# Two rows of the gating stage built by VectorE and a trip through HBM, and a silu ring of four

## The chip, the cores and the metric

The kernel runs on all 8 cores of one Trainium2 chip, one sample of the batch on each, with no traffic between cores. The time is that of the slowest core in microseconds (us) on the device; of several runs the median counts.

## What is computed

One block of a diffusion backbone, depth 1: 2048 tokens of width 1024 and 256 context tokens for each sample. A normalization with a shift and a scale from a conditioning vector feeds one wide input projection; a retention branch with 4 heads and a gating branch work on its columns, and a merge and an output projection follow. What the change touches:

```
u   = gelu(u)                                     # (N, 1024)
v_g = layer_norm(gelu(v_g), ln_g, ln_b)           # over the 1024 columns
vc  = v_g in chunks of 128 tokens and 8 groups of 128 columns
mixed = einsum('gpq,bcqgd->bcpgd', ws, vc) + bs   # ws (8, 128, 128), bs (8, 128)
y_b = u * mixed * silu(z_b)
merged = sigmoid(g_a) * (y_a @ w_proj_a) + sigmoid(g_b) * (y_b @ w_proj_b)
x = x + gt_x * (merged @ w_out)                   # gt_x (1024): the output gate of the sample
out = rms_norm(x, final_norm_g)
```

`layer_norm` ends with `* ln_g + ln_b`. Since `ws` works on the tokens of a chunk and `ln_b` on the columns, the part of `ln_b` is an additive term, `ln_b[column] * sum over q of ws[g, p, q]`. The kernel calls that term together with `bs` `bias2`: one 128x128 block (columns x tokens) for each group.

## The kernel before

All tiles have 128 partitions. After the start come four heads; each has a backward pass over 16 chunks and a forward pass, and the next head's projections are woven into the forward pass by hand. In the last head the projection of `u` (L664) is woven in instead. Every engine's order of work is written out by hand, and engines wait for each other by counted semaphores (`wait_ge`, `then_inc`). The rest runs in four stages.

- **The gating projection** (`pe_gate`, its first loop; the matmuls are recorded at the line of the helper `group`, L353, with `wV`). 16 token tiles; a tile is 2 groups of 8 matmuls into two PSUM banks, and alternate tiles use alternate bank pairs. ScalarE puts a GELU on the two halves (L1076, L1077), VectorE takes their statistics (L1391, L1392) and joins them (L1396), GpSimd makes the factor and the offset of the normalization in three short operations (L1612 to L1618), and ScalarE writes the normalized tile `vln` (L1083). TensorE needs the banks of tile t - 2 empty (`vg_act`).
- **The rows.** In front of tile 10 TensorE runs `pe_rows`: eight f32 matmuls (L723, two pieces each in the records) multiply `ln_b`, broadcast to 128 partitions (`lnbb`), with `wsT32` and give the offset rows in two PSUM banks; eight more (L730) multiply a matrix of ones with eight diagonal matrices that hold the output gate `gcol`, and so lay the gate out as a row on every partition. The diagonals come from VectorE after tile 7 (L1400), from an identity that SP loads (`id32`). After tile 11 VectorE adds `bs` to the first (L1406, `bias2`) and copies the second to `gtb` (L1411). SP loads `wsT32`, `lnbb`, `bsb` and `id32` at L1693 to L1697 when the last retention block is done, and goes on to the loads of `w_out` (L1702) only when the row matmuls are done (L1698).
- **The second projection** (`pe_gate`, its second loop; matmuls at L353 with `wZ`). 32 steps n, a step being one group g and one block of 512 tokens. TensorE runs 8 matmuls for `z_b` into one of four banks and 4 short ones (L771) that mix `vln` over tokens into another of four. ScalarE takes the silu of `z_b` into `szb` (L1089), GpSimd multiplies it with `u` in place (L1626), VectorE turns the mix into `mxb` with `ln_g` and `bias2` (L1420), and one step later multiplies the two into `y_b` (L1429). `szb` and `mxb` have two buffers each. These waits set the pace:

```
if n >= 4: pe.wait_ge(zb_act.sem, zb_act[n - 4])     # TensorE: bank emptied by silu n-4
if n >= 4: pe.wait_ge(mix_done.sem, mix_done[n - 4]) # TensorE: bank emptied by L1420 of n-4
if n >= 2: act.wait_ge(yb_done.sem, yb_done[n - 2])  # ScalarE: szb buffer free
```

- **The merge and the output projection** (`pe_merge`). 32 steps of 4 groups of 8 matmuls, then 16 token tiles of 16 matmuls. GpSimd multiplies the rows of `w_out` with `gtb` (L1644) during the merge; step 0 needs the last silus and products of the stage before.

The gate `gcol` itself is computed in head 0's backward pass (L1153), as eight columns of 128 partitions.

Of the kernel before, what the change touches and what calls it, by code (L numbers as in the profile page):

```python
# [6 lines left out]
F32 = mybir.dt.float32  # L7
BF16 = mybir.dt.bfloat16
AF = mybir.ActivationFunctionType
ALU = mybir.AluOpType  # L10
# [43 lines left out]
def build():  # L54
# [9 lines left out]
    colv_d = dram_in("colv", [128, 72])  # L64
    fg_d = dram_in("fg", [1, D])
    lnb_d = dram_in("lnb", [1, D])
    bs_d = dram_in("bs", [1, 8 * 128])
    ropec_d = dram_in("ropec", [128, 2, 64])
    ident_d = dram_in("ident", [128, 128])
    wsT_d = dram_in("wsT", [128, 8, 128])  # L70
    wh_d = dram_in("wh", [H, 128, 4, 8, 256])
    wB_d = dram_in("wB", [3, 128, 8, D])
    w4_d = dram_in("w4", [8, 128, 4, 8, 128])
    wout_d = dram_in("wout", [128, 8, D])
    y_d = nc.dram_tensor("y", [N, D], F32, kind="ExternalOutput").ap()
# [11 lines left out]
    colv = m.take("colv", [128, 72], F32)  # L87
# [88 lines left out]
    lnbb = m.take("lnbb", [128, D], F32)  # L176
    wsT32 = m.take("wsT32", [128, 8, 128], F32)
    wsT = m.take("wsT", [128, 8, 128], BF16)
    m = Cursor(nc, misc_at)
    bsb = m.take("bsb", [128, 8, 128], F32)  # L180
    bias2 = m.take("bias2", [128, 8, 128], F32)
    szb = [m.take(f"szb{i}", [128, 512], F32) for i in range(2)]
# [4 lines left out]
    m = Cursor(nc, wst_at)  # L187
    id32 = m.take("id32", [128, 128], F32)
    ones = m.take("ones", [128, 128], F32)
    diag = m.take("diag", [128, 8, 128], F32)  # L190
# [59 lines left out]
    d_c3 = ev("d_c3", range(4), 16)  # L250
# [64 lines left out]
    ones_set = ev("ones_set", [0])  # L315
    diag_done = ev("diag_done", [0])
    gt_mm = ev("gt_mm", range(2))
    gtb_done = ev("gtb_done", range(2))
    b2_mm = ev("b2_mm", range(2))
    b2_done = ev("b2_done", range(2))  # L320
# [395 lines left out]
    def pe_rows(pe):  # L716

        pe.wait_ge(d_c3.sem, d_c3[3])
        pe.wait_ge(yn_done.sem, yn_done[H - 1, NT - 1])
        for half in range(2):  # L720
            for gi in range(4):
                g = half * 4 + gi
                last = pe.matmul(ps[4 + half][:, gi * 128:(gi + 1) * 128], lnbb[:, g * 128:(g + 1) * 128],  # L723
                                 wsT32[:, g, :], start=True, stop=True)
            last.then_inc(b2_mm.sem, 1)
        pe.wait_ge(diag_done.sem, diag_done[0])
        pe.wait_ge(ones_set.sem, ones_set[0])
        for half in range(2):
            for j in range(4):
                last = pe.matmul(ps[6 + half][:, j * 128:(j + 1) * 128], ones[:], diag[:, half * 4 + j, :],  # L730
                                 start=True, stop=True)
            last.then_inc(gt_mm.sem, 1)

    def pe_gate(pe):
# [330 lines left out]
    def act_gate(act):  # L1065
# [316 lines left out]
    def dve_gate(dve):  # L1382
# [3 lines left out]
        for tt in range(NT):  # L1386
# [10 lines left out]
            if tt == 7:  # L1397
                dve.wait_ge(d_c3.sem, d_c3[3])
                for j in range(8):
                    last = dve.tensor_scalar(out=diag[:, j, :], in0=id32[:], scalar1=gcol[:, j:j + 1], scalar2=None,  # L1400
                                             op0=ALU.mult)
                last.then_inc(diag_done.sem, 1)
            if tt == 11:
                for half in range(2):
                    dve.wait_ge(b2_mm.sem, b2_mm[half])
                    dve.tensor_tensor(out=bias2[:, half * 4:(half + 1) * 4, :],  # L1406
                                      in0=ps[4 + half][:].rearrange("p (a b) -> p a b", a=4),
                                      in1=bsb[:, half * 4:(half + 1) * 4, :], op=ALU.add).then_inc(b2_done.sem, 1)
                for half in range(2):
                    dve.wait_ge(gt_mm.sem, gt_mm[half])  # L1410
                    dve.tensor_copy(out=gtb[:, half * 512:(half + 1) * 512],  # L1411
                                    in_=ps[6 + half][:]).then_inc(gtb_done.sem, 1)
        dve.wait_ge(b2_done.sem, b2_done[1])
        for n in range(33):
# [10 lines left out]
            if n >= 1:  # L1425
                g, tb = divmod(n - 1, 4)
                dve.wait_ge(mix_done.sem, mix_done[n - 1])
                dve.wait_ge(uz_done.sem, uz_done[n - 1])
                dve.tensor_tensor(out=ybt(g, slice(tb * 512, (tb + 1) * 512)), in0=mxb[(n - 1) % 2][:],  # L1429
                                  in1=szb[(n - 1) % 2][:], op=ALU.mult).then_inc(yb_done.sem, 1)  # L1430
# [169 lines left out]
    def pool_gate(pool):  # L1600
# [3 lines left out]
        pool.memset(ones[:], 1.0).then_inc(ones_set.sem, 1)  # L1604
# [18 lines left out]
        for n in steps32:  # L1623
            g, tb = divmod(n, 4)
            pool.wait_ge(zb_act.sem, zb_act[n])
            pool.tensor_tensor(out=szb[n % 2][:], in0=szb[n % 2][:], in1=ybt(g, slice(tb * 512, (tb + 1) * 512)),  # L1626
                               op=ALU.mult).then_inc(uz_done.sem, 1)

    def pool_merge(pool):
# [3 lines left out]
        for n in steps32:  # L1633
# [7 lines left out]
            if tb in (1, 3) and dtile < 4:  # L1641
                pc = 2 * dtile + tb // 2
                pool.wait_ge(d_wst[pc % 2].sem, d_wst[pc % 2][pc])
# [40 lines left out]
    def sp_forward(sp, h, b):  # L1684
        if b > 0:
            sp_ytr(sp, h, b - 1)
        sp_ktr(sp, h + 1, b)

    def sp_rest(sp):
        for b in blocks:  # L1690
            sp_ytr(sp, H - 1, b)
        sp.wait_ge(ya_done.sem, ya_done[H - 1, 3])
        sp.dma_start(out=wsT32[:], in_=wsT_d).then_inc(d_c3.sem, 16)  # L1693
        sp.dma_start(out=lnbb[:], in_=lnb_d.partition_broadcast(128)).then_inc(d_c3.sem, 16)
        sp.dma_start(out=bsb[:].rearrange("p a b -> p (a b)"),
                     in_=bs_d.partition_broadcast(128)).then_inc(d_c3.sem, 16)
        sp.dma_start(out=id32[:], in_=ident_d).then_inc(d_c3.sem, 16)  # L1697
        sp.wait_ge(gt_mm.sem, gt_mm[1])  # L1698
# [87 lines left out]
def _prepare(inputs):  # L1786
# [8 lines left out]
    colv = np.zeros((128, 72), f32)  # L1795
# [12 lines left out]
    colv[:, 68:72] = g["ret_decay_bwd"][0][None, :]  # L1808
    shared["colv"] = colv
    shared["fg"] = np.ascontiguousarray(g["final_norm_g"][None, :])  # L1810
    shared["lnb"] = np.ascontiguousarray(g["mlp_ln_b"][0][None, :])
    shared["bs"] = np.ascontiguousarray(g["mlp_bs"][0].reshape(1, 8 * 128))
    shared["ropec"] = ropec
    shared["ident"] = np.eye(128, dtype=f32)
# [33 lines left out]
```

## Time and profile before

| what | value |
|---|---|
| time, median of 3 runs | 831.13 us |
| lowest of the 3 | 830.03 us |
| span of the profiled execution, slowest core | 829.9 us |
| spans of the 8 cores in it | 826.5 to 829.9 us |

The span runs from the first to the last instruction of a core; the profiled execution has no other time of its own, and its span lies 0.1 us under the lowest run and 1.2 us under the median. In the rows below a group of columns in brackets is the idle time of the engine ahead of the row, and who ended it. PE is TensorE, DVE VectorE, ACT ScalarE, POOL GpSimd and SP the engine that issues most loads; a "q" behind the name is the engine's queue for DMAs.

### The profile page before, as it was taken

The page shows a single profiled execution, that of the slowest core. Times are in us where ns is not written, and L with a number is a line of the kernel's source. Part 1 is how long each engine was busy: PE and PEld are TensorE (multiplying, and loading weights), DVE is VectorE, ACT ScalarE, POOL GpSimd, SP SyncE. Part 2 cuts the span into 40 slices and gives each one's busy share as a digit, 9 for nine tenths or more (in the row PEclk, how much of TensorE's full clock was granted, in tenths as well). Part 3 has the DMA queues.
Part 4 walks back from the last instruction along what each step waited for, and adds up shares of the span by engine and source line. Part 5 has one row for each costly group of instructions (what it writes and reads, how often), then busy time and mean ns, then how long its engine had stood idle before and what let it go on. Part 6 is the DMA issues. An engine that isn't in the chain of part 4 may idle for free.

```text
span 829.9 us, 14932 instructions; the slowest of 8 cores (826.5 to 829.9 us)
## 1 busy us (share of the span) xinstructions
PE 783.1 (94%) x4672; PEld 428.0 (52%) x4672; DVE 441.9 (53%) x749; ACT 412.1 (50%) x886; POOL 329.2 (40%) x416
## 2 busy tenths in 40 slices
PE   0388999999999999999999999999999999999997
PEld 0255656675766667555544544444444444444443
DVE  0447768777887778753525458871111111111676
ACT  5677576767768775876546552231111111111444
POOL 2224526743763567156613246654343322211000
PEclk9999999999999999999999999999999999999999
DMA  8998572225215212653072141000433122210496
GB/s 173 208 237 174 99 115 44 39 49 92 40 40 91 51 28 52 115 102 28 13 152 55 52 74 30 1 26 26 102 77 78 74 51 51 51 51 1 185 291 235
DMA packets 49788, 71.66 MB, mean 86 GB/s; under 512 B 36272, under 2 KB 36528, under 8 KB 48304
## 3 DMA queue, kind: packets, MB, share of 16 engines
q0 software_dynamic: 5760, 29.62, 21.0%
q1 hardware_dynamic: 43808, 40.82, 18.0%
q8 instruction: 40, 0.66, 0.3%
q14 instruction: 36, 0.29, 0.1%
q10 hardware_dynamic: 144, 0.26, 0.1%
HBM read 83.54 MB, written 8.39 MB: 111 GB/s over the span
## 4 chain that ended last, share of the span: by engine, by line
PE 87%; ACT 6%; issue 2%; DMA 2%; DVE 2%; ACTq 0%; SPq 0%; DVEq 0%
PE ps L353 59%; PE ps L523 10%; PE ps L664 7%; PE ps L566 5%; ACT sb_junk L821 2%; PE ps L630 2%; PE ps L583 1%; DMA sb_xs<-x 1%; DMA sb_ropec<-ropec 1%; PE ps L465 1%; PE ps L771 1%; DVE sb_xb L1138 0%; ACT sb_rope L958 0%; PE ps L444 0%; ACT sb_Tb L903 0%
## 5 line engine op out<-in xcount | busy, mean ns | idle before, releaser
L353 PE MATMUL ps<-sb_hxT,sb_w4s 128*128 128x512 bf16 x512 | 115.7, 379 | 0.1
L1436 DVE TENSOR_TENSOR sb_sga<-ps,sb_sga 128x512 f32<-128x512 f32 x32 | 22.1, 692 | 174.5 <-ACT sb_sgb L1099 174.5
L1098 ACT ACTIVATE sb_sga<-ps 128x512 f32<-128x512 f32 x32 | 19.1, 597 | 178.2 <-PE ps L353 178.2
L1636 POOL TENSOR_TENSOR sb_mT<-sb_sga,sb_sgb 128x512 bf16<-128x512 f32 x32 | 40.5, 1265 | 154.6 <-DVE sb_sgb L1437 154.6
L523 PE MATMUL ps<-sb_hxT,sb_wh 128*128 128x512 bf16 x384 | 89.7, 379 | 0.0
L353 PEld LDWEIGHTS ps<-sb_hxT,sb_w4s 128*128 128x128 bf16 x512 | 50.0, 98 | 60.4 <-issue 0.2
L1500 POOL TENSOR_TENSOR sb_qfb<-sb_q,sb_qdec 128x256 bf16<-128x256 bf16 x64 | 43.0, 672 | 80.0 <-DVE sb_kS L1229 58.8
L1486 POOL TENSOR_TENSOR sb_k<-sb_rtmp 128x512 bf16<-128x512 f32 x32 | 41.3, 1311 | 72.2 <-DVE sb_rtmp L1191 72.2
L566 PE MATMUL ps<-sb_hxT,sb_wh 128*128 128x512 bf16 x256 | 64.4, 379 | 0.0
L353 PE MATMUL ps<-sb_wh,sb_hxT 128*128 128x256 bf16 x512 | 62.4, 277 | 0.0
L353 PE MATMUL ps<-sb_hxT,sb_wZ 128*128 128x512 bf16 x256 | 60.4, 379 | 1.1 <-ACT sb_szb L1089 0.3
L353 PE MATMUL ps<-sb_yaT,sb_w4s 128*128 128x512 bf16 x256 | 60.5, 379 | 0.0
L664 PE MATMUL ps<-sb_hxT,sb_wU 128*128 128x512 bf16 x256 | 58.5, 379 | 0.0
L1253 DVE SCALAR_TENSOR_TENSOR sb_S<-sb_S,sb_gC,ps 128x512 f32<-128x512 f32 x60 | 44.6, 744 | 25.0 <-PE ps L630 24.4
L523 PEld LDWEIGHTS ps<-sb_hxT,sb_wh 128*128 128x128 bf16 x384 | 37.6, 98 | 36.3
L1240 DVE SCALAR_TENSOR_TENSOR sb_S<-sb_S,sb_gC,ps 128x512 f32<-128x512 f32 x60 | 44.9, 748 | 21.5 <-PE ps L583 11.2
L353 PEld LDWEIGHTS ps<-sb_wh,sb_hxT 128*128 128x128 bf16 x512 | 50.9, 100 | 9.7
L353 PE MATMUL ps<-sb_wV,sb_hxT 128*128 128x512 bf16 x256 | 55.6, 379 | 0.0
L353 PE MATMUL ps<-sb_woutb,sb_mT 128*128 128x512 bf16 x256 | 55.4, 379 | 0.0
L903 ACT ACTIVATE sb_Tb<-sb_S 128x512 bf16<-128x512 f32 x64 | 39.6, 628 | 13.3 <-DVE sb_S L1240 9.0
L1190 DVE TENSOR_TENSOR sb_rtmp<-ps,sb_rope 128x512 f32<-128x512 f32 x64 | 43.8, 684 | 4.4 <-PE ps L444 2.2
L926 ACT ACTIVATE sb_Sf<-sb_S 128x512 bf16<-128x512 f32 x64 | 39.9, 624 | 11.7 <-DVE sb_S L1253 11.6
(169 smaller groups left out, 1438.5 us busy)
## 6 DMA issues: line engine op xcount, KB each, us to landing
sb_xs<-x SPq DMA_DIRECT2D x32, 512.0 KB, 9.9
sb_wh<-wh POOLq DMA_DIRECT2D x16, 512.0 KB, 9.3
sb_w4s<-w POOLq DMA_DIRECT2D x8, 1024.0 KB, 9.3
y<-sb_xs SPq DMA_DIRECT2D x15, 512.0 KB, 4.2
sb_wm<-wm POOLq DMA_DIRECT2D x12, 512.0 KB, 12.8
sb_wst<-wout SPq DMA_DIRECT2D x8, 512.0 KB, 4.4
sb_wU<-wB POOLq DMA_DIRECT2D x1, 2048.0 KB, 15.5
sb_wV<-wB POOLq DMA_DIRECT2D x1, 2048.0 KB, 15.3
```

The source lines that it names most:

```text
L353: last = pe.matmul(out, l, r, start=(i == 0), stop=(i == len(pairs) - 1))
L523: last = pe.matmul(ps[bank][:], wh[:, w, kt, half * 128:(half + 1) * 128], hxT[:, kt, b * 512:(b + 1) * 512], start=(kt == 0), stop=(kt == 7))
L566: last = pe.matmul(ps[zn % 4][:], wh[:, 3, kt, dt * 128:(dt + 1) * 128], hxT[:, kt, tb * 512:(tb + 1) * 512], start=(kt == 0), stop=(kt == 7))
L664: last = pe.matmul(ps[n % 4][:], wU[:, kt, g * 128:(g + 1) * 128], hxT[:, kt, tb * 512:(tb + 1) * 512], start=(kt == 0), stop=(kt == 7))
L903: act.activation(out=Tb[:, c, :, :], in_=S32[:, 1, cur, :, :], func=AF.Copy).then_inc(tb_done.sem, 1)
L926: act.activation(out=Sf[c % 2][:], in_=S32[:, 0, c % 2, :, :], func=AF.Copy).then_inc(sf_done.sem, 1)
L1190: dve.tensor_tensor(out=rt[:, 0, :], in0=ps[bank][:], in1=(cs, sn)[f], op=ALU.mult)
L1240: dve.scalar_tensor_tensor(out=S32[:, 1, 1 - cur, :, :], in0=S32[:, 1, cur, :, :], scalar=gC[:, 4 + h:5 + h], in1=ps[6 + (c + 1) % 2][:].r ...
L1253: dve.scalar_tensor_tensor(out=S32[:, 0, 1 - cur, :, :], in0=S32[:, 0, cur, :, :], scalar=gC[:, h:h + 1], in1=ps[6][:].rearrange("p (a b) ...
L1486: pool.tensor_tensor(out=dst[:, f, :], in0=rt[:, 0, :], in1=rt[:, 1, :], op=(ALU.subtract, ALU.add)[f]).then_inc(rope_add.sem, 1)
L1500: pool.tensor_tensor(out=qfb[c % 3][:, 0, :, :], in0=q, in1=qdec[:, h, 0, :].unsqueeze(1).broadcast_to([128, 2, 128]), op=ALU.mult)
L1636: pool.tensor_tensor(out=mT[:, dtile, tb * 512:(tb + 1) * 512], in0=sga[n % 2][:], in1=sgb[n % 2][:], op=ALU.add).then_inc(m_done.sem, 1)
```

## The change

- The f32 row matmuls (`pe_rows`), the diagonals, the identity, the matrix of ones and the two results' copies out of PSUM go. TensorE's waits for them in steps 2 and 3 of the second projection become waits for work of the last head.
- The offset row: SP loads `ws` in its other layout (`wsn`, 128 tokens p x 8 x 128), VectorE sums it over q after tile 2 into `wsum` (128 x 8), SP stores that to a row in HBM and reads it back broadcast to 128 partitions (`wrow`). After tile 9 VectorE makes `bias2` with eight multiply-adds, with `ln_b` as a column of `colv`, which grows from 72 to 80 columns.
- The gate row: SP stores `gcol` to another row in HBM, behind its transposes for the first block in head 0's forward pass, and reads it back into `gtb` in the last stage's batch of loads. GpSimd waits for it before its first product with `w_out`.
- `szb` has four buffers, and moves to the place that `wsn` and `wrow` had; so silu 0 waits for `bias2`, and silu n from 4 on for the product of n - 4.

```diff
-    def pe_rows(pe):
...
     def pe_gate(pe):
...
-            if tt == 10:
-                pe_rows(pe)
...
-            elif n >= 2:
-                pe.wait_ge(b2_done.sem, b2_done[n - 2])
+            elif n == 2:
+                pe.wait_ge(yn_done.sem, yn_done[H - 1, NT - 1])
...
-            elif n >= 2:
-                pe.wait_ge(gtb_done.sem, gtb_done[n - 2])
+            elif n == 2:
+                pe.wait_ge(sf_next.sem, sf_next[H - 1, NT - 2])
+            elif n == 3:
+                pe.wait_ge(pt_done.sem, pt_done[H - 1, 3])
...
     def act_gate(act):
...
             act.wait_ge(zb_mm.sem, zb_mm[n])
-            if n >= 2:
-                act.wait_ge(yb_done.sem, yb_done[n - 2])
-            act.activation(out=szb[n % 2][:], in_=ps[zb_bank(n)][:], func=AF.Silu).then_inc(zb_act.sem, 1)
+            if n == 0:
+                act.wait_ge(b2_done.sem, b2_done[0])
+            elif n >= 4:
+                act.wait_ge(yb_done.sem, yb_done[n - 4])
+            act.activation(out=szb[n % 4][:], in_=ps[zb_bank(n)][:], func=AF.Silu).then_inc(zb_act.sem, 1)
...
     def dve_gate(dve):
...
-            if tt == 7:
-                dve.wait_ge(d_c3.sem, d_c3[3])
-                for j in range(8):
-                    last = dve.tensor_scalar(out=diag[:, j, :], in0=id32[:], scalar1=gcol[:, j:j + 1], scalar2=None,
-                                             op0=ALU.mult)
-                last.then_inc(diag_done.sem, 1)
-            if tt == 11:
...
+            if tt == 2:
+                dve.wait_ge(d_wsn.sem, d_wsn[0])
+                dve.reduce_sum(out=wsum[:], in_=wsn[:], axis=mybir.AxisListType.X).then_inc(wsum_done.sem, 1)
+            if tt == 9:
+                dve.wait_ge(d_wrow.sem, d_wrow[0])
+                dve.wait_ge(d_bsb.sem, d_bsb[0])
+                for g in range(8):
+                    last = dve.scalar_tensor_tensor(out=bias2[:, g, :], in0=wrow[:, g, :],
+                                                    scalar=colv[:, 72 + g:73 + g], in1=bsb[:, g, :],
+                                                    op0=ALU.mult, op1=ALU.add)
+                last.then_inc(b2_done.sem, 1)
...
     def sp_forward(sp, h, b):
...
+        if h == 0 and b == 0:
+            sp.wait_ge(ab_done.sem, ab_done[11])
+            sp.dma_start(out=row_d[0].rearrange("(g p) -> p g", p=128), in_=gcol[:],
+                         allow_slow_non_contiguous=True).then_inc(d_gtw.sem, 16)
...
     def sp_rest(sp):
...
-        sp.dma_start(out=wsT32[:], in_=wsT_d).then_inc(d_c3.sem, 16)
-        sp.dma_start(out=lnbb[:], in_=lnb_d.partition_broadcast(128)).then_inc(d_c3.sem, 16)
+        sp.dma_start(out=wsn[:], in_=ws_d).then_inc(d_wsn.sem, 16)
         sp.dma_start(out=bsb[:].rearrange("p a b -> p (a b)"),
-                     in_=bs_d.partition_broadcast(128)).then_inc(d_c3.sem, 16)
-        sp.dma_start(out=id32[:], in_=ident_d).then_inc(d_c3.sem, 16)
-        sp.wait_ge(gt_mm.sem, gt_mm[1])
+                     in_=bs_d.partition_broadcast(128)).then_inc(d_bsb.sem, 16)
+        sp.wait_ge(d_gtw.sem, d_gtw[0])
+        sp.dma_start(out=gtb[:], in_=row_d[0:1, :].partition_broadcast(128)).then_inc(d_gtb.sem, 16)
+        sp.wait_ge(wsum_done.sem, wsum_done[0])
+        sp.dma_start(out=row_d[1].rearrange("(g p) -> p g", p=128), in_=wsum[:],
+                     allow_slow_non_contiguous=True).then_inc(d_wsw.sem, 16)
+        sp.wait_ge(d_wsw.sem, d_wsw[0])
+        sp.dma_start(out=wrow[:].rearrange("p a b -> p (a b)"),
+                     in_=row_d[1:2, :].partition_broadcast(128)).then_inc(d_wrow.sem, 16)
```

GpSimd's and VectorE's uses of `szb` go by n % 4 too, and GpSimd's `memset` of the ones goes.

## Rows read from the trace of the kernel before

**Rows 1.** The page: the chain that ended last, share of the span by engine.
```profile
PE 87%; ACT 6%; issue 2%; DMA 2%; DVE 2%; ACTq 0%; SPq 0%; DVEq 0%
```

**Rows 2.** The chain in order of time, 423 to 490 us: start, us, what.
```profile
423.01 34.53 PE ps L353 x160
457.54 1.78 PE ps L723 x16
459.32 1.79 PE ps L730 x16
...
487.94 1.28 ACT L1089
```

**Rows 3.** The chain in order of time, 489 to 512 us.
```profile
489.98 1.89 PE ps L353 x8
491.86 0.22 PE ps L771 x4
492.09 1.73 PE ps L353 x8
...
501.84 0.07 issue
501.90 1.89 PE ps L353 x8
...
506.04 1.89 PE ps L353 x8
```

**Rows 4.** The waits in 489 to 548 us: total us, times, longest.
```profile
ACT sb_szb L1089 <- DVE sb_ybA L1429: 24.0, 16, 2.6
```

**Rows 5.** The chain in order of time, the whole span.
```profile
547.37 272.99 PE ps L353 x1264
```

**Rows 6.** The timeline of the gating projection: start, us, engine, what, idle before.
```profile
436.29 0.21 DVE L1396 BATCH_NORM_AGGREGATE sb_lmv<-sb_lst 128x2 f32<-128x12 f32 x1 [0.17 <-DVE sb_lst L1392]
...
453.68 1.64 DVE L1400 TENSOR_SCALAR sb_diag<-sb_id,sb_gcol 128x128 f32<-128x128 f32 x8
...
457.75 0.60 ACT L1076 ACTIVATE sb_g<-ps 128x512 f32<-128x512 f32 x1 [0.91 <-PE ps L353]
...
459.00 0.69 DVE L1391 BATCH_NORM_STATS2 sb_lst<-sb_g 128x6 f32<-128x512 f32 x1 [1.79 <-ACT sb_g L1077]
...
460.46 0.21 DVE L1396 BATCH_NORM_AGGREGATE sb_lmv<-sb_lst 128x2 f32<-128x12 f32 x1 [0.17 <-DVE sb_lst L1392]
```

**Rows 7.** The timeline of the second projection, from 501.5 us.
```profile
501.17 0.75 DVE L1420 SCALAR_TENSOR_TENSOR sb_mxb<-ps,sb_colv,sb_bias 128x512 f32<-128x512 f32 x1
...
501.84 0.68 DVE L1429 TENSOR_TENSOR sb_ybA<-sb_mxb,sb_szb 128x512 bf16<-128x512 f32 x1
...
503.65 1.56 DVE L1429 TENSOR_TENSOR sb_ybA<-sb_mxb,sb_szb 128x512 bf16<-128x512 f32 x1 [0.27 <-POOL sb_szb L1626]
...
505.31 0.75 DVE L1420 SCALAR_TENSOR_TENSOR sb_mxb<-ps,sb_colv,sb_bias 128x512 f32<-128x512 f32 x1
```

**Rows 8.** DMA issues of the whole span: KB each, median us from issue to landing.
```profile
sb_lnbb<-lnb SPq DMA_DIRECT2D x1, 512.0 KB, 6.4
sb_bsb<-bs SPq DMA_DIRECT2D x1, 512.0 KB, 16.2
sb_fgb<-fg SPq DMA_DIRECT2D x1, 512.0 KB, 3.7
sb_yT<-sb_ynb SPq DMA_TRANSPOSE x16, 3.1
...
sb_id<-ident SPq DMA_DIRECT2D x1, 64.0 KB, 20.2
```

**Rows 9.** DMA queues in 140.9 to 144.5 us, around one `ynb` transpose: packets, MB.
```profile
q1 hardware_dynamic: 1056, 0.26, 37.8%
```

**Rows 10.** The timeline of SP's queue, 400 to 480 us.
```profile
422.78 0.54 SPq L1697 DMA_DIRECT2D sb_id<-ident x1
```

**Rows 11.** GpSimd's product in the second projection, ns min/median/max.
```profile
L1626 POOL TENSOR_TENSOR sb_szb<-sb_szb,sb_ybA x16: 1147/1157/1642, 490.0 to 520.0; 128x512 f32<-128x512 f32 x16
```

More of the change, by code:

```diff
@@ L63, in build @@
     wm_d = dram_in("wm", [12, 128, 2, 8, 128])
-    colv_d = dram_in("colv", [128, 72])
+    colv_d = dram_in("colv", [128, 80])
     fg_d = dram_in("fg", [1, D])
-    lnb_d = dram_in("lnb", [1, D])
     bs_d = dram_in("bs", [1, 8 * 128])
     ropec_d = dram_in("ropec", [128, 2, 64])
-    ident_d = dram_in("ident", [128, 128])
     wsT_d = dram_in("wsT", [128, 8, 128])
+    ws_d = dram_in("ws", [128, 8, 128])
     wh_d = dram_in("wh", [H, 128, 4, 8, 256])
@@ L74, in build @@
     wout_d = dram_in("wout", [128, 8, D])
+    row_d = nc.dram_tensor("rows", [2, D], F32, kind="Internal").ap()
     y_d = nc.dram_tensor("y", [N, D], F32, kind="ExternalOutput").ap()
@@ L86, in build @@
     yaT = m.take("yaT", [128, 8, N], BF16)
-    colv = m.take("colv", [128, 72], F32)
+    colv = m.take("colv", [128, 80], F32)
     acol = m.take("acol", [128, 2, 8], F32)
@@ L175, in build @@
     m = Cursor(nc, const_at)
-    lnbb = m.take("lnbb", [128, D], F32)
-    wsT32 = m.take("wsT32", [128, 8, 128], F32)
+    wsn = m.take("wsn", [128, 8, 128], F32)
+    wrow = m.take("wrow", [128, 8, 128], F32)
     wsT = m.take("wsT", [128, 8, 128], BF16)
+    m = Cursor(nc, const_at)
+    szb = [m.take(f"szb{i}", [128, 512], F32) for i in range(4)]
     m = Cursor(nc, misc_at)
@@ L181, in build @@
     bias2 = m.take("bias2", [128, 8, 128], F32)
-    szb = [m.take(f"szb{i}", [128, 512], F32) for i in range(2)]
+    wsum = m.take("wsum", [128, 8], F32)
+    m.off += 4096 - 32
     mxb = [m.take(f"mxb{i}", [128, 512], F32) for i in range(2)]
@@ L186, in build @@
     wst = [m.take(f"wst{i}", [128, D], F32) for i in range(2)]
[L187 to L190, printed above, removed]
     m = Cursor(nc, wst_at + 8192)
@@ L249, in build @@
     d_wsT = ev("d_wsT", [0], 16)
-    d_c3 = ev("d_c3", range(4), 16)
+    d_wsn = ev("d_wsn", [0], 16)
+    d_bsb = ev("d_bsb", [0], 16)
+    d_gtw = ev("d_gtw", [0], 16)
+    d_gtb = ev("d_gtb", [0], 16)
+    d_wsw = ev("d_wsw", [0], 16)
+    d_wrow = ev("d_wrow", [0], 16)
     d_w4 = [ev(f"d_w4_{i}", [t for t in range(8) if t % 2 == i], 16) for i in range(2)]
@@ L314, in build @@
     u_act = ev("u_act", steps32)
[L315 to L320, printed above, removed]
+    wsum_done = ev("wsum_done", [0])
+    b2_done = ev("b2_done", [0])
     vg_mm = ev("vg_mm", range(NT))
@@ L714, in pe_forward_last @@
             pe_o(pe, h, c)
-    def pe_rows(pe):
[L718 to L732, printed above, removed]
     def pe_gate(pe):
@@ L1396, in dve_gate @@
             dve.bn_aggr(lmv[:, t2, :], lst[:, t2, :]).then_inc(lmv_done.sem, 1)
-            if tt == 7:
-                dve.wait_ge(d_c3.sem, d_c3[3])
-                for j in range(8):
-                    last = dve.tensor_scalar(out=diag[:, j, :], in0=id32[:], scalar1=gcol[:, j:j + 1], scalar2=None,
-                                             op0=ALU.mult)
-                last.then_inc(diag_done.sem, 1)
-            if tt == 11:
[L1404 to L1413, printed above, removed]
+            if tt == 2:
[9 more added lines that the diff above has]
+                last.then_inc(b2_done.sem, 1)
+        dve.wait_ge(b2_done.sem, b2_done[0])
         for n in range(33):
@@ L1429, in dve_gate @@
                 dve.tensor_tensor(out=ybt(g, slice(tb * 512, (tb + 1) * 512)), in0=mxb[(n - 1) % 2][:],
-                                  in1=szb[(n - 1) % 2][:], op=ALU.mult).then_inc(yb_done.sem, 1)
+                                  in1=szb[(n - 1) % 4][:], op=ALU.mult).then_inc(yb_done.sem, 1)
     def dve_merge(dve):
@@ L1625, in pool_gate @@
             pool.wait_ge(zb_act.sem, zb_act[n])
-            pool.tensor_tensor(out=szb[n % 2][:], in0=szb[n % 2][:], in1=ybt(g, slice(tb * 512, (tb + 1) * 512)),
+            pool.tensor_tensor(out=szb[n % 4][:], in0=szb[n % 4][:], in1=ybt(g, slice(tb * 512, (tb + 1) * 512)),
                                op=ALU.mult).then_inc(uz_done.sem, 1)
@@ L1794, in _prepare @@
     shared["wm"] = np.ascontiguousarray(np.stack([np.stack([wmod[:, :, a], wmod[:, :, b]], axis=1) for a, b in pairs]))
-    colv = np.zeros((128, 72), f32)
+    colv = np.zeros((128, 80), f32)
     colv[:, 0:24] = _col_layout(g["b_mod"][0])
@@ L1808, in _prepare @@
     colv[:, 68:72] = g["ret_decay_bwd"][0][None, :]
+    colv[:, 72:80] = _col_layout(g["mlp_ln_b"][0])
     shared["colv"] = colv
     shared["fg"] = np.ascontiguousarray(g["final_norm_g"][None, :])
-    shared["lnb"] = np.ascontiguousarray(g["mlp_ln_b"][0][None, :])
     shared["bs"] = np.ascontiguousarray(g["mlp_bs"][0].reshape(1, 8 * 128))
     shared["ropec"] = ropec
-    shared["ident"] = np.eye(128, dtype=f32)
+    shared["ws"] = np.ascontiguousarray(g["mlp_ws"][0].transpose(1, 0, 2))
     shared["wsT"] = np.ascontiguousarray(g["mlp_ws"][0].transpose(2, 0, 1))
```

3 lines of the change are left out of this document (2 added, 1 removed).

## The prediction

> **What bounds the kernel now.** I read the page first: TensorE makes up 87% of the chain that ended last [rows 1]. Removing work from another engine can help only where TensorE waits for it. So I then followed the chain in order of time through the three stages that the change touches.
>
> In the stage of the gating projection (L353 with `wV`) the chain is one unbroken run of TensorE: 160 matmuls in 34.53 us (ten token tiles of 16, 3.45 us a tile), then the 16 pieces of L723 in 1.78 us, the 16 of L730 in 1.79 us, then the other tiles [rows 2]. The f32 row matmuls stand in line with the projection, and nothing runs beside them on that engine.
>
> In the stage of the second projection (L353 with `wZ` and L771, 32 steps) a step that doesn't wait takes 1.73 + 0.22 = 1.95 us (eight matmuls and four short ones); a step after a stop takes 1.89 + 0.22 = 2.11 us and a piece of "issue" of 0.07 us stands ahead of it [rows 3]. From 501.84 us every second step starts with such a stop; a pair takes 506.04 - 501.90 = 4.14 us where two steps without a stop take 3.90. What TensorE waits for is the bank that ScalarE's silu must empty, and ScalarE waited 24.0 us for L1429 on VectorE, 16 times [rows 4]: `szb` has two buffers, and silu n needs the product n - 2 finished.
>
> From 547.37 us the chain is TensorE for 272.99 us without a break, up to a tail of under 10 us [rows 5]. So whatever TensorE gains before 547 us reaches the end one to one.
>
> **The row matmuls leave.** Removed from the path: 1.78 + 1.79 = 3.57 us [rows 2]. Does another engine then set the pace? In tile 9 ScalarE sat idle 0.91 us before the first GELU half, waiting for TensorE, and VectorE 1.79 us before its statistics [rows 6]; both keep up with 3.45 us a tile without the pause. So I take 3.57; the bounds are 0 (the pause was needed by the engines behind) and 3.6.
>
> **What VectorE gets instead.** The sum (`reduce_sum`, 1024 elements a partition) comes after tile 2's aggregate, which ends at 436.29 + 0.21 = 436.50 us. The trace has no sum; the nearest row, the statistics of 512 elements, takes 0.69 us, two of them 1.4 us [rows 6]; from below the scaled 128x128 row of L1400, 0.28 us, can't be more than an underestimate. 1.4 us fits the 1.8 us gap. The eight multiply-adds after tile 9 are like the eight operations of L1400, which took 1.64 us together [rows 6]; at eight separate starts of 0.28 us they are 2.2 us, and at the 0.75 us of the 128x512 multiply-add [rows 7] 6.0 us. I take 2.2. They overrun the gap by 0.4 us, hidden by slack: ScalarE has 0.9 us of idle time in a tile, and TensorE needs the GELU of tile t only at tile t + 2, which is 3.45 - 1.1 = 2.3 us after that GELU ends. Together some 3.1 us. At 6.0 us the overrun is 4.2, and 1.1 us reaches the path. The removed copies and additions (L1406, L1411) gave VectorE time back there; I count nothing for it.
>
> **The way through HBM.** The sum waits for a 512 KB load that SP issues first of its batch, at about 420 us; the second of the batch before, `lnb`, landed in 6.4 us [rows 8], so it is there long before tile 2. The sum ends at about 436.50 + 1.4 = 437.9 us. The row is stored (128 x 8 numbers of four bytes, 1024 separate pieces), waited for, and read back to 128 partitions. The trace has no four-byte store. The nearest row by pieces is the transposition of `ynb`: a DMA of the same SP queue, 1056 packets, 3.1 us to landing [rows 8, 9]. From above: the slowest landing in this stretch is that of the small `ident` load, 20.2 us, because 512 KB loads and `wZ` were ahead of it [rows 8]. The bytes issued at 420 us stay nearly the same (three loads of 512 KB instead of three and a small one), so that batch is out when `ident` landed, 422.8 + 20.2 = 443.0 us [rows 8, 10]. I take 443.0 + 3.1 + 6.4 (the broadcast `lnb`) = 452.5 us for the row's arrival; the ends are 437.9 + 3.1 + 3.7 = 444.7 and 437.9 + 20.2 + 16.2 = 474.3.
>
> When is it due? VectorE reaches the new wait after tile 9's aggregate, at 460.67 us [rows 6]. Behind the waiting instruction stand the statistics of tile 10, which would start at 459.00 + 3.45 = 462.45 us without the pause. With 3.1 us of slack and 2.2 us of work, the row may land as late as 462.45 + 3.1 - 2.2 = 463.4 us. The margin is 11 us; I take no cost. At the late end the cost is 474.3 - 463.4 = 10.9 us.
>
> The Trainium skill, page "DMA: Bandwidth & Descriptors", section "Rules for kernel authors", says that a non-contiguous last dimension becomes one descriptor per element, and advises rearranging it. That speaks against the two stores; no row here prices a four-byte piece, and by the rule alone the sum stays as above unless a piece costs several times a transposition's.
>
> Other moves: the gate row's store stands behind the two transposes that SP issues for head 1's first block, after the gate has been computed (L1153) in head 0's backward pass. Behind it on SP is the `yT` transpose, which is read two blocks later, so even 20 us there delay a transfer that nobody awaits. Its read-back lands with the batch above and is needed only in the merge. The `wout` loads on SP now wait for the new rows instead of L730: due in the merge, after 547 us. The new waits of TensorE at steps 2 and 3 are for the last head, long over, and ScalarE comes to silu 0 with its table load at 487.94 us [rows 2], 3.6 us earlier without the pause, when `bias2` is long there. The wider `colv` adds 4 KB to 36 KB at the start. All nothing.
>
> **The ring of four.** Silu n now waits for the product n - 4, so the four banks empty as TensorE fills them. Step 4 still begins with a stop (the first silu waits for the table load of 1.28 us at 487.94 us [rows 2]), which leaves 2.11 + 27 x 1.95 = 54.76 us from 489.98 us to the merge [rows 3]. Now it is 547.37 - 489.98 = 57.39 us. Gain 2.6 us.
>
> Is VectorE or GpSimd then the bound? L1429 took 0.68 us when it started before GpSimd's product and 1.56 us when GpSimd was in the way, while L1420 took 0.75 in both cases [rows 7]. GpSimd's product takes 1.16 us in the median [rows 11]. If the two products alternate strictly, a step needs 1.16 + 0.68 = 1.84 us, under 1.95. Bounds of the gain: 2.6 us, and a loss of 7.9 us (second rival).
>
> The Trainium skill, page "SBUF — State Buffer", section "SBUF: two separate sides", calls the port pair of VectorE and GpSimd an exclusive lock: whichever starts first holds it for the whole instruction. The two durations agree. By that rule the order of starts decides, which is the second rival.
>
> **Sum.** 3.57 + 2.6 = 6.2 us. Against the profiled execution: span 829.9 - 6.2 = 823.7 us. The median of the runs shown is 1.2 us above that span, so 831.1 - 6.2 = 824.9 us.
>
> **Rivals.**
> 1. The ring gives nothing: VectorE still meets GpSimd every second product, because a step's four links (silu, product, multiply-add, product) keep their order. For it: the port conflict remains. Against: silu no longer waits for the conflict. Only 3.57 goes: 827.6 us.
> 2. Slower: GpSimd, freed by the ring, starts each product just before VectorE's, so that every L1429 takes 1.56 us. A step on VectorE is then 501.84 - 501.17 = 0.67, plus 1.56, plus 505.31 - (503.65 + 1.56) = 0.10, so 2.33 us [rows 7]; 28 steps take 65.2 us, 7.9 more than now, net 831.1 - 3.57 + 7.9 = 835.4 us. It is slower than before once the mean step passes (57.39 + 3.57) / 28 = 2.18 us. Against: when TensorE sets the pace, GpSimd's product follows the silu and ends before the next step's multiply-add is done, so VectorE waits for its rest only.
> 3. Slower: the stored row comes late. Store and read-back together over 463.4 - 437.9 = 25.5 us cost time, and over 25.5 + 6.2 = 31.7 us the change loses. At the late end: 831.1 - 6.2 + 10.9 = 835.8 us.
> 4. The pause was useful: with no gap the chain GELU, statistics, normalization can't hold 3.45 us, and only the ring's 2.6 us stay: 828.5 us. Against: the idle times of tile 9.
>
> **Chances.** Forecast 0.76; rival 1: 0.10; rival 2: 0.04; rival 3: 0.04; rival 4: 0.06. The time is the forecast's, 824.9 us. The range 822 to 829 us takes in the forecast with some 3 us for the spread of runs, and rivals 1 and 4. A change under 2%, 16.6 us, is about what a measurement of this kernel can't tell from none; no case reaches it, so within 2% has 0.97, faster 0.01 and slower 0.02.
>
> **What would show it.** Right: no f32 matmul on TensorE; 256 matmuls of the gating projection in one run of about 55 us; a second projection without a stop after step 4, 54.8 us long; ScalarE's wait for L1429 near zero; VectorE without a wait at the new multiply-adds. Wrong: L1429 at 1.56 us in every step, stops of TensorE between the 9th and 32nd step, or a wait of VectorE for the DMA of `wrow`.

## The result, and the profile after

The changed kernel takes 838.77 us in the median of 4 runs, against 830.63 us of the kernel before: ratio 1.0094, 95% interval 1.0077 to 1.0111. One of the four executions of each kernel was much slower (860 us after, 927 before) and shifts these medians a little; those of the other three are 838.03 and 830.13 us. So the change is about 8 us slower, where 6.2 us of gain were forecast, and it lies 9.8 us over the upper end of the range. The difference is under 2%, to which the prediction gave 0.97, and its interval doesn't reach 1.

The profiled execution after has a span of 836.8 us on core 5, the core that was the slowest before too (829.9 us). The chains of waits of the two executions can be laid beside each other on that core:

| stretch of core 5 | before, us | after, us | difference |
|---|---|---|---|
| start to a common matmul of head 0 | 125.20 | 123.05 | -2.15 |
| from there to the end of head 0's forward pass | 48.43 | 55.19 | +6.76 |
| heads 1 to 3 | 249.38 | 249.39 | 0.0 |
| gating projection and the first step of the second projection | 60.77 | 65.89 | +5.12 |
| the rest of the second projection, to the merge | 63.59 | 60.95 | -2.64 |
| merge and the end | 282.5 | 282.3 | -0.2 |

Two stretches lose 12 us together, one of them in a stage far from the gating projection. (The start differs by such amounts without any change: before, the gating projection began at 420.03 us on core 0 and at 423.01 on core 5.)

**The gating projection.** These are pieces of the chain in order of time, after (start, us, what; compare [rows 2, 5]):

```profile
442.30 24.99 DMA rows<-sb_wsum
...
467.35 6.07 DMA sb_wrow<-rows
...
481.70 11.59 PE ps L353 x40
...
554.47 272.83 PE ps L353 x1264
```

Where the chain before was TensorE without a break, it now runs through the stored row: 25 us for the store, 6 us for the read-back. VectorE's timeline in the same stretch (against [rows 6]) shows who waits:

```profile
441.03 1.19 DVE L1383 TENSOR_REDUCE sb_wsum<-sb_wsn 128x8 f32<-128x1024 f32 x1
...
465.08 0.21 DVE L1380 BATCH_NORM_AGGREGATE sb_lmv<-sb_lst 128x2 f32<-128x12 f32 x1 [0.17 <-DVE sb_lst L1376]
473.58 2.19 DVE L1388 SCALAR_TENSOR_TENSOR sb_bias<-sb_wrow,sb_colv,sb_bsb 128x128 f32<-128x128 f32 x8 [8.29 <-DMA sb_wrow<-rows]
475.69 0.69 DVE L1375 BATCH_NORM_STATS2 sb_lst<-sb_g 128x6 f32<-128x512 f32 x1
```

The sum took 1.19 us and the eight multiply-adds 2.19 us, about what they were taken to be (1.4 and 2.2). But they start 8.29 us after VectorE was ready, and the statistics of tile 10 wait behind them. TensorE feels it two tiles later (the waits of 425 to 500 us, and the windows: us, then busy time and instructions of each engine, and the granted clock as PEclk):

```profile
DVE sb_bias L1388 <- DMA sb_wrow<-rows: 8.3, 1, 8.3
...
PE ps L353 <- ACT sb_g L1059: 5.7, 1, 5.7
```

```profile
440.00:470.00 30.00, 30.00 (x141) 13.58 (x140) 12.51 (x25) 19.74 (x27) 8.30 (x24) 1.00 0.63 66
...
481.00:488.00 7.00, 6.30 (x17) 2.29 (x18) 2.99 (x6) 4.01 (x6) 2.08 (x6) 0.54 0.00 0
```

The second price stands in the last row: after 5.7 us of idle time TensorE was granted 0.54 of its full clock, close to the lower of its two levels (1.2 of 2.4 GHz). The 40 matmuls from 481.70 us took 11.59 us; at the pace of [rows 2], 34.53 / 160 = 0.216 us each, they would have taken 8.63. That is 3.0 us more. From 488 us on the granted clock was 1.00 again.

**The second projection** did what was forecast. From step 4 to the merge it took 554.47 - 499.71 = 54.76 us in steps of 1.95 us without a stop; it was 57.39. ScalarE's wait for VectorE's product, 24.0 us before [rows 4], is 3.5 us, and it mostly waits for TensorE now (waits of 499 to 555 us):

```profile
ACT sb_szb L1073 <- PE ps L353: 33.7, 25, 1.4
...
ACT sb_szb L1073 <- DVE sb_ybA L1408: 3.5, 3, 1.6
```

**Head 0** was not expected to change. TensorE, busy all of 137 to 153 us before, is busy for 12.08 of these 16 us after, at a granted clock of 0.89 (windows as above; before, then after):

```profile
137.00:153.00 16.00, 16.00 (x121) 10.97 (x119) 11.00 (x22) 11.12 (x32) 10.62 (x13) 1.00 0.20 34
137.00:153.00 16.00, 12.08 (x72) 7.35 (x71) 8.10 (x15) 6.29 (x16) 7.12 (x9) 0.89 0.26 34
```

The chain from 137 to 152 us holds three pieces of this kind:

```profile
137.72 1.33 another core or an unknown queue
...
142.60 1.63 another core or an unknown queue
...
145.90 4.05 another core or an unknown queue
```

The profile names no engine and no transfer of this core that ended these waits. TensorE's timeline in that stretch:

```profile
145.57 1.47 PE L353 MATMUL ps<-sb_wh,sb_hxT 128*128 128x256 bf16 x12
149.38 2.77 PE L353 MATMUL ps<-sb_wh,sb_hxT 128*128 128x256 bf16 x12 [2.34 <-issue]
```

These are three groups of eight matmuls. In the program a wait can stand ahead of a group only, and TensorE stops after the twelfth, in the middle of the second group, with "issue" as the reason. VectorE, ScalarE and GpSimd stop as well: from 148.2 to 149.4 us all four stand still. The waits of 137 to 153 us ("remote" is again a releaser that the profile can't name):

```profile
POOL sb_qfb L1479 <- remote: 4.8, 2, 4.6
DVE sb_rtmp L1174 <- remote: 4.2, 1, 4.2
...
ACT sb_v L861 <- remote: 2.3, 1, 2.3
```

SP's queue and the strip of the DMA engines (40 slices of 130 to 156 us, 0.65 us each, busy tenths) show what was going on:

```profile
131.22 0.52 SPq L1670 DMA_DIRECT2D rows<-sb_gcol  x1
138.91 1.22 SPq L1649 DMA_TRANSPOSE sb_yT<-sb_ynb  x1
144.24 7.05 SPq L1640 DMA_TRANSPOSE sb_kn<-sb_k  x2
```

```profile
DMA  1273300000000004970000000000002729130000
...
q14 instruction: 1, 0.01, 0.7%
```

The gate row's store was issued at 131.22 us. The two transposes of SP's line L1640 took 7.05 us to issue, and the strip is empty from the 19th to the 30th slice, 141.7 to 149.5 us: the transpose issued at 144.24 us moved nothing until then. The one packet of the queue that the profile calls instruction, taken here to bring the engines their instructions, needed 0.7% of 16 engines x 26 us = 2.9 us. Before, in the same 26 us, it needed 0.4 us:

```profile
q14 instruction: 1, 0.01, 0.1%
```

It is so on all eight cores: 0.5% to 0.9% after, 0.1% before. Here too TensorE's clock adds to the loss: of the three groups above, the half behind the stop took 2.77 us, the half ahead of it 1.47, and from 150 to 156 us the granted clock was 0.76.

### The profile page after: what moved, and what is told of

Its sections match the earlier page's. It is cut to its first block, busy times and chain, and to the rows that moved or that the text cites. A ratio compares the mean times of both kernels' runs of the same rounds, so it can differ in the third digit from the quotient of the medians.

```text
span 836.8 us, 14862 instructions; the slowest of 8 cores (829.3 to 836.8 us)
## 1 busy us (share of the span) xinstructions
PE 780.9 (93%) x4640; PEld 424.7 (51%) x4640; DVE 437.3 (52%) x746; ACT 412.3 (49%) x886; POOL 326.5 (39%) x415
## 4 chain that ended last, share of the span: by engine, by line
PE 80%; ACT 6%; DMA 5%; DVE 4%; issue 3%; POOL 1%; another core or an unknown queue 1%; ACTq 0%; DVEq 0%; SPq 0%; POOLq 0%
PE ps L353 54%; PE ps L523 9%; PE ps L664 7%; PE ps L566 5%; DMA rows<-sb_wsum 3%; PE ps L630 1%; ACT sb_junk L803 1%; PE ps L583 1%; DMA sb_ropec<-ropec 1%; PE ps L465 1%; PE ps L753 1%; DMA sb_wrow<-rows 1%; DVE sb_rtmp L1175 1%; POOL sb_k L1465 1%
## 5 line engine op out<-in xcount | busy, mean ns | idle before, releaser
L1479 POOL TENSOR_TENSOR sb_qfb<-sb_q,sb_qdec 128x256 bf16<-128x256 bf16 x64 | 42.9, 670 | 84.3 <-DVE sb_kS L1213 58.8
L353 PE MATMUL ps<-sb_wV,sb_hxT 128*128 128x512 bf16 x256 | 58.4, 392 | 5.7 <-ACT sb_g L1059 5.7
```

Of the source, the lines that this page charges most:

```text
L353: last = pe.matmul(out, l, r, start=(i == 0), stop=(i == len(pairs) - 1))
L1479: pool.tensor_tensor(out=qfb[c % 3][:, 0, :, :], in0=q, in1=qdec[:, h, 0, :].unsqueeze(1).broadcast_to([128, 2, 128]), op=ALU.mult)
```

## The experiments

Theory: the two stores in four-byte pieces cost it all, the gate row's in head 0 and the sum row's by its lateness. Rivals: one of them alone does; or moved waits and the missing pause of TensorE do (then a kernel without the stores is no faster than before). The first four kernels took the stores apart. The kernel before took 829.4 us beside them.

**Without the gate's pieces.** The gate row is not stored, and another row is read in its place (the output gate is left out).

```diff
-            sp.dma_start(out=row_d[0].rearrange("(g p) -> p g", p=128), in_=gcol[:], ...
-        sp.dma_start(out=gtb[:], in_=row_d[0:1, :].partition_broadcast(128)).then_inc(d_gtb.sem, 16)
+        sp.dma_start(out=gtb[:], in_=fg_d.partition_broadcast(128)).then_inc(d_gtb.sem, 16)
```

> The changed kernel without the four-byte store of the gate: the gate row is read from another row of the inputs, so the output gate is not the reference's. Theory (the 1024 four-byte pieces hold up head 0's forward pass): the unexplained idle time of all engines between 137 and 152 us goes, head 0's forward pass is back at 48.4 us between the same two matmuls where the changed kernel took 55.2, and the time falls by 4 to 9 us from 838.8 (the cores lost 4.2 to 9.0 us there) to about 832. Rival (it comes from moved addresses, the wider colv or a disturbed run): 838.8 as before, the idle time stays.

825.43 us, ratio 0.9946 (0.9927 to 0.9964). The stop in head 0 is gone on all cores. The sum row still lands late, and VectorE waits 1.5 to 4.9 us, which the slack nearly covers: TensorE waits 0 to 2.3 us. The time fell by 13.3 us, more than the 4 to 9 expected, since the sum row came earlier too; three kernels further down look for the reason.

**Without the sum's pieces.** The sum row is not stored, and `bs` is read in its place (the term with `ln_b` is left out).

```diff
-        sp.dma_start(out=row_d[1].rearrange("(g p) -> p g", p=128), in_=wsum[:], ...
-                     in_=row_d[1:2, :].partition_broadcast(128)).then_inc(d_wrow.sem, 16)
+                     in_=bs_d.partition_broadcast(128)).then_inc(d_wrow.sem, 16)
```

> The changed kernel without the four-byte store of the sum: the row is read back from another row of the inputs without the wait for a store, so the offset part of the bias is not the reference's; the sum itself is still made. Theory (the store's 14 to 25 us make the row late): VectorE does not wait at the eight multiply-adds, the gating projection is 57.2 us long instead of 62.2 to 65.9, the time falls by 5 to 9 us to 830 to 833. Rival (without the pause for the row matmuls the engines behind TensorE cannot hold 3.45 us a tile): the stage stays over 60 us with TensorE waiting for GELUs, the time falls by less than 2 us.

832.03 us, ratio 1.0026 (1.0016 to 1.0036). The gating stage no longer waits for the row, and head 0 keeps its loss. A good measure of that loss is the time from the first to the fourth `yT` transpose on SP's queue, all in head 0: 42.9 us on every core before, 47.6 to 52.3 after, 48.0 to 50.8 here.

**Without both.** Both edits together.

> The changed kernel without both four-byte stores (both rows read from other inputs, gate and offset not the reference's). Theory: what is left is the removed row matmuls, 3.57 us, and the ring of four, 2.6 us, so 830.6 - 6.2 = 824.4 us. Rival (the forecast's gains are not there either, as the engines behind TensorE need the pause): 827 to 829 us.

824.18 us, ratio 0.9927 (0.9912 to 0.9943): all that was lost comes back, with the gain that was forecast. So neither store alone made the loss. No cost of the moved waits shows.

**Runs of 32 bytes.** Nothing is left out: both rows are stored in the order in which the partitions hold them, 8 numbers at a time, and the two readers step over the row.

```diff
-            sp.dma_start(out=row_d[0].rearrange("(g p) -> p g", p=128), in_=gcol[:], ...
+            sp.dma_start(out=row_d[0].rearrange("(p g) -> p g", g=8), in_=gcol[:]) ...
-        sp.dma_start(out=row_d[1].rearrange("(g p) -> p g", p=128), in_=wsum[:], ...
+        sp.dma_start(out=row_d[1].rearrange("(p g) -> p g", g=8), in_=wsum[:]) ...
-                                                    in0=wrow[:, g, :],
+                                                    in0=wrow[:, :, g],
```

> The changed kernel with both rows stored in the order of the partitions: 128 runs of 32 bytes instead of 1024 pieces of 4, read back as they lie, and VectorE and GpSimd read the row with a step of 8 elements. The outputs are the reference's. Theory (the cost goes with the number of pieces): each store lands in 2 to 5 us, no engine stops in head 0, the time is 824 to 826 us. Rival (any store to HBM that is read back is slow, or the stepped reads cost: GpSimd's eight products over 2.35 us each): 830 us or more.

824.23 us, ratio 0.9924 (0.9905 to 0.9942): faster than the kernel before and the changed one. Its DMA issues (KB each, us to landing; core 5) and its timeline of TensorE at the place of the stop:

```profile
rows<-sb_gcol SPq DMA_DIRECT2D x1, 4.0 KB, 1.6
rows<-sb_wsum SPq DMA_DIRECT2D x1, 4.0 KB, 6.2
```

```profile
142.44 2.78 PE L353 MATMUL ps<-sb_wh,sb_hxT 128*128 128x256 bf16 x24
```

The same 24 matmuls run through in 2.78 us. Two parts of the expectation missed without a cost. The sum row landed in 6.1 to 10.2 us, not in 2 to 5, but store and read-back together stayed at 11.1 to 15.8 us. GpSimd's eight products with the stepped row took 2.86 us each instead of 2.35, in the merge, which is no longer for it. So the way through HBM was sound; the shape of the store was the price.

The gain can be read piece by piece. On core 0 the gating projection and step 0 are one run of TensorE (start, us, what):

```profile
422.49 56.98 PE ps L353 x264
```

Step 1 starts 57.20 us after its start, and 60.77 us before the change: 3.57 us less, the two rows' matmuls to the hundredth.

What made the pieces dear, their number or their place? Two kernels without pieces got the gate's store back in head 0, with addresses apart, and one got a single column of it.

**512 bytes apart**, in a tensor of its own, not read (both rows replaced as above):

```diff
+    far_d = nc.dram_tensor("far", [D, 128], F32, kind="Internal").ap()
+            sp.dma_start(out=far_d[:, 0].rearrange("(g p) -> p g", p=128), in_=gcol[:], ...
```

> The kernel without pieces (gate row and sum row neither stored nor read back, other data read in their place; 824.2 us), and in head 0 the store of the 1024 four-byte numbers back in its place, but each to an address 512 bytes from the next; it is not read. If the number of pieces makes the price, head 0 loses the same 7 to 8 us as with neighbouring pieces: 831 to 833 us. If the price is that many pieces fall into the same few lines of HBM, head 0 keeps its length: 824 to 825 us.

823.63 us, ratio 0.9922 (0.9904 to 0.9939); landings of 2.6 to 3.8 us; 43.3 us from the first to the fourth transpose, as with the runs. As many pieces, and no loss.

**64 bytes apart**: the same with `far_d` of shape [D, 16].

> The kernel without pieces (other data read in place of both rows; 824.2 us), with the store of the 1024 four-byte gate numbers in head 0, each 64 bytes from the next, and not read. Neighbours (4 bytes apart) cost head 0 about 7 us, pieces 512 bytes apart nothing, landing in 2.6 to 3.8 us. If what counts is that two pieces share 64 bytes or less, nothing is lost here either: 823 to 825 us, landing under 5 us. If larger stretches count (512 bytes), the pieces land in over 8 us and head 0 loses most of its 7 us: 829 to 832 us.

824.02 us (one run), landings of 2.6 to 4.2 us, 43.3 us again.

**One column of neighbours**: 128 pieces in 512 bytes (`far_d` of shape [1, 128], `in_=gcol[:, 0:1]`).

> The kernel without pieces (other data read in place of both rows; 824.2 us), with a store of one gate column only in head 0: 128 four-byte numbers, neighbours, 512 bytes in all, not read. If each piece costs its share of the price, an eighth of it: landing in 3 to 5 us, head 0 loses under 1 us, 824 to 825.5 us. If the price is that of one crowded stretch, and the eight stretches of the whole row go side by side, landing stays at 11 to 20 us and head 0 loses its 7 us: 830 to 832 us.

824.33 and 825.57 us. Neither expectation was met in full: head 0 lost little, as the first said (43.3 to 44.7 us), but the landings are 6.8 to 12.3 us where they are given, over the 3 to 5 of an eighth's share. The slowest of its landings, on core 4, with the median of the two `yT` transposes beside it (3.1 us before [rows 8]):

```profile
sb_yT<-sb_ynb SPq DMA_TRANSPOSE x2, 5.5
far<-sb_gcol SPq DMA_DIRECT2D x1, 0.5 KB, 12.3
```

By these kernels the place counts more than the number: 1024 pieces 64 bytes apart land in 2.6 to 4.2 us, 128 pieces 4 bytes apart in 6.8 to 12.3, and the 128 runs of 32 bytes, as many as those and neighbours too, landed in 1.6 us in the same place of head 0. Distances between 4 and 64 bytes weren't tried, and what in the chip makes neighbouring pieces slow isn't shown.

**Why does all stop?** One more store of the gate in neighbouring pieces, in the kernel with the runs, in the middle of the merge, with no reader and no transposes near.

```diff
+            if pc == 4:
+                sp.dma_start(out=row2_d[0].rearrange("(g p) -> p g", p=128), in_=gcol[:], ...
```

> The kernel with the 32-byte runs (824.2 us), and one more store of the gate columns in 1024 four-byte pieces, issued by SP in the middle of the merge, to a row that nobody reads; nothing in the merge waits for it, and no transposition is near it. Theory A (while the pieces are written, the DMA engines hold up all else that they carry, the engines' own instructions among it): TensorE stops there for some microseconds without a wait for data, 3 to 8 us, time 827 to 832 us. Theory B (head 0 loses its 7 us only because the transposes of the keys, issued by SP behind the store, come late): the pieces land as slowly as before, but the merge keeps its length and the time stays at 824.2 us, within 1 us.

824.67 us, ratio 0.9929 (0.991 to 0.9948): no loss, as theory B said. But the transfers show what theory A said. The store landed in 11.0 to 20.7 us where the landing is given. On core 7 (588 to 606 us) a packet of the instruction queue took 1.2% of 16 x 18 us = 3.5 us, as slow as in head 0, and transfers beside it, of GpSimd's queue too, were slow:

```profile
q14 instruction: 1, 0.01, 1.2%
...
sb_w4s<-w POOLq DMA_DIRECT2D x1, 1024.0 KB, 19.5
sb_wst<-wout SPq DMA_DIRECT2D x1, 512.0 KB, 16.6
```

In the kernel with the runs, on the same core and in the same 18 us, these are 0.2%, 10.4 and 7.8 us. What the DMA engines carry is held up in both places, and TensorE doesn't stop in the merge (25.00 us busy of 25, 585 to 610 us). A likely reason, which no run separates, is that its weights are loaded ahead and that its engines take instructions slowly: 95 matmuls in 20 us of the merge (585 to 605 us), 149 in 20 us of head 0 (130 to 150 us; core 5 of the kernel with the runs). That late instructions are what stops head 0 is argued, not shown: it rests on the stop within a group of matmuls and on the slow packet, and a kernel that separates it from late data wasn't tried. With one column of neighbours the packet was slow too (0.4% to 0.6% of 26 us, 1.7 to 2.5 us), and the engines hardly stopped.

**Why is the sum row later when the gate row is there?** Alone, the two prices are 7.8 us (832.03 - 824.18) and 1.2 us (825.43 - 824.18), and together they came to some 14 (14.6 by 838.77 - 824.18, 13.9 by the ratios). In the first kernel of the next three both stores stay and another row is read for the gate (the output gate is left out); in the second the gate row alone is stored in runs, and nothing is left out; in the third, as the second, the two rows stand 252 KB apart (`row_d` has 64 rows, and the sum row is the last).

> The changed kernel, but the gate row's read-back reads another row (so the gate is wrong there); both stores stay. The two stores together cost 4 us more than their two prices alone add up to. If the read-back of the freshly written row in the last batch of loads is what delays the sum row, the store of the sum lands in 11 to 20 us as it did without the gate's pieces, and the time is near 824.2 + 7.8 + 1.2 = 833 us. If not, it stays at 836 to 839 us, with landings of 14 to 25 us.

> The changed kernel, with the gate row alone stored as 128 runs of 32 bytes (and read back as in the change); the sum row stays in 1024 pieces. Head 0 should keep its length. Theory 1 (reading the gate row back ahead of the sum's store is what made that store and its read-back take 28.3 to 31.1 us in the changed kernel, against 24.2 to 27.6 without it): 28 to 31 us again, VectorE waits 5.6 to 8.3 us, time 828 to 830 us. Theory 2 (the gate's pieces in head 0 made it so, through the later start of the stage or in another way): 24 to 27.6 us, a wait of 1.5 to 5 us, time 825 to 826 us.

> As the kernel with the gate row in runs and the sum row in pieces (830.5 us; store and read-back 27.6 to 30.5 us), but the two rows stand 252 KB apart in HBM, not next to each other. If the sum's pieces are held up because the gate row that is being read 128 times lies beside them, store and read-back take 24 to 27.6 us again, as with another row read, and the time is 825 to 826.5 us. If it is the reading itself, wherever the row lies, 27.6 to 30.5 us and 829.5 to 831 us.

| kernel | gate row read back | store + read-back of the sum, us, by core | time, us | ratio |
|---|---|---|---|---|
| changed kernel | yes | 28.3 to 31.1 | 838.77 | 1.0094 |
| both stored, other row read | no | 24.5 to 25.5 (4 cores), 31.9, 32.6 | 833.46 | 1.0044 (1.0024 to 1.0064) |
| without the gate's pieces | no | 24.2 to 27.6 | 825.43 | 0.9946 |
| gate in runs, sum in pieces | yes | 27.6 to 30.5 | 830.53 | 1.0002 (0.9992 to 1.0013) |
| the same, rows far apart | yes | 26.2 to 28.6 | 827.65 | 0.997 (0.9958 to 0.9981) |
| both in runs | yes | 11.1 to 15.8 | 824.23 | 0.9924 |

Reading the gate row back is what delays the sum row (the fourth row of the table against the third, as the first theory said, with VectorE waiting 4.8 to 7.7 us). About half of it goes when the rows stand apart, between what the two theories gave; what the other half is stays open, and also whether it counts that the row had been written by the kernel. In the second row the time met the 833 us expected without the read-back. Its cores are those of one execution of 841.31 us, 8 us over the median, so the two late ones don't stand for the time in the table; why they were late stays open. With the true price of the sum's pieces, 830.53 - 824.23 = 6.3 us, the parts add up: 824.2 + 7.8 + 6.3 = 838.3 us.

**The ring alone.** The kernel with the runs, with two silu buffers again.

```diff
-            elif n >= 4:
-                act.wait_ge(yb_done.sem, yb_done[n - 4])
+            elif n >= 2:
+                act.wait_ge(yb_done.sem, yb_done[n - 2])
```

> The kernel with the 32-byte runs (824.2 us), with the silu ring back at two buffers. If the ring alone is worth the 2.6 us of the prediction, 826.8 us, with stops of TensorE every second step and ScalarE's wait for the product of n - 2 at some 24 us. If it was the earlier start or the missing row matmuls that took the stops away, 824.2 us.

826.18 us, ratio 0.9951 (0.9935 to 0.9967), 1.95 us over the kernel with the runs. In the profile the second projection takes 541.93 - 484.56 = 57.37 us from step 4 on (57.39 before, 54.76 with four buffers), and the stops are back; so the ring alone is worth 2.6 us in the profile and 2 us in the medians. The waits of ScalarE and the chain (core 3):

```profile
ACT sb_szb L1073 <- DVE sb_ybA L1408: 24.0, 16, 2.6
...
ACT sb_szb L1073 <- DVE sb_ybB L1408: 17.6, 12, 2.1
```

```profile
504.68 0.07 issue
504.75 1.89 PE ps L353 x8
506.64 0.22 PE ps L753 x4
506.86 1.73 PE ps L353 x8
508.59 0.22 PE ps L753 x4
508.81 0.07 issue
```

## Why the prediction was wrong

**The row matmuls and the ring: right.** Both terms stand as worked out. With both rows in runs the gating stretch is 3.57 us shorter, the second projection takes the 54.76 us of the text to the hundredth, and the time shows the gain: 5.2 us by the medians, 6.3 by the ratio, where 6.2 were forecast. VectorE kept up without the pause, so rival 4 fell; the stops went, so rival 1 fell; GpSimd's product beside VectorE's (rival 2) made most of VectorE's products longer (0.80 and 1.18 us in the median of the two halves, not 1.56), but no step.

**The store of the gate row: wrong.** The step "Other moves ... All nothing" looked along SP's queue for who waits behind the store, found a transfer that nobody awaited, and stopped there. What the store held up was what other queues moved at the same time, and all engines stood still with it. A term put at nothing cost 7.8 us, the lower clock after the stop included. The Trainium skill, page "DMA: Bandwidth & Descriptors", section "Back-pressure in remote DMA", says of transfers between cores that writes which stall hold up the other queues of the same DMA engine too. The trace agrees for these stores into HBM: packets of the instruction queue at 2.9 us in head 0 and 3.5 in the merge, against 0.4 us before, and a load of GpSimd's queue at 19.5 us against 10.4.

**The store of the sum row: a term mis-sized.** The text took 3.1 us, by the row that was nearest in the number of packets, and 20.2 us as the upper end. It took 13.9 to 25.0 us in the changed kernel. The number of pieces was the wrong thing to go by: 1024 pieces 64 bytes apart land in 2.6 to 4.2 us, 1024 neighbours in 11 us and more. The 20.2 us of the upper end were no bound either; and the load of `wZ` that the text puts ahead of `ident` was issued behind it (423.55 against 422.78 us).

The rule of the Trainium skill that the prediction weighed (page "DMA: Bandwidth & Descriptors", section "Rules for kernel authors": one descriptor for each element) pointed the right way, and the kernels with pieces apart show that one descriptor for each element isn't by itself what cost the time here.

**The due time: right, and so the wait of rival 3 came true.** It set the price at what store and read-back need over 25.5 us: 31.1 - 25.5 = 5.6 us on core 5. With the 3.0 us of the lower clock that is 8.6; the gating stretch lost 5.12 + 3.57 = 8.7. On all eight cores TensorE's wait for the late GELU is that excess within 0.3 us (3.1 to 5.7 us after; none on a core that needed 25.1 us without the gate's pieces). But over 25.5 us rival 3 only costs time; the change needed over 31.7 us to lose by it, and no core took that long. By its rule 0.6 us of gain would have been left, and with the sum's pieces alone the kernel is even with the one before (ratio 1.0002). The sign came with the clock and the gate row's store, which are in no rival, so the 835.8 us of rival 3 are near the result by luck. The chance of 0.04 was too small all the same, since it rested on one row for an operation that the trace didn't have.

**The clock: in no step.** The stop of 5.7 us in the gating projection cost 8.7 with the lower clock behind it.

**The sum**, with what was measured: -6.2 + 7.8 + 6.3 = +7.9 us; the two medians differ by 8.1.

## What to carry to other kernels

Store a small row in the order in which the partitions hold it, here in runs of 32 bytes, and let the reader step over it. Four-byte pieces 64 bytes apart were cheap to store as well, but no run read such a row back. A transfer has to be costed for everything that the DMA engines carry beside it, not only for those who wait on its own queue. An operation that the trace lacks deserves a wide range: here a late row, to which one row gave 0.04, and a store that holds up its neighbours, which was put at nothing, decided the sign.

## What was not expected of the hardware

- 1024 neighbouring four-byte pieces (4 KB) landed in 11 to 27 us, where 512 KB in wide rows took 3.7 [rows 8]; 128 neighbours already took 6.8 to 12.3, and 1024 pieces 64 bytes apart 2.6 to 4.2.
- The issue of the store is cheap (0.52 us on SP), and the engines stop only 6 to 18 us later, TensorE within a group of matmuls.
- Reading the stored gate row to 128 partitions slowed the store of the sum's pieces in the row beside it: 27.6 to 30.5 us for store and read-back, against 24.2 to 27.6 with another row read, and 26.2 to 28.6 with the rows 252 KB apart.
- After 5.7 us of idle time the granted clock was 0.54 over the next 7 us, and 3.0 us were lost on 40 matmuls.
